# A feed-forward product done as seven block products where there were eight

## The edit

Each weight chunk (256 columns, 2048 rows) is seen as two by two blocks of 128 columns and 1024 rows, and the 768 tokens as two halves of 384. The four result blocks, which took eight block products of 8 matmuls each, are built from seven: VectorE forms four sums of weight blocks (S1 to S4, 128x1024 bfloat16 each) per chunk and four sums of the activation blocks (T1 to T4, 128x384 each); ScalarE copies a partial sum from one PSUM bank to another three times per chunk, where further products are accumulated on it, and copies one product (`rest`) to SBUF, from where VectorE adds it to two result blocks. In the first product ScalarE also takes the maximum of two blocks out of four. The first chunk of each group in the first product, and the last three chunks of all, keep the eight block products: 123 of the 128 chunks take seven. The inner features go in slabs of 2048 instead of halves of 4096, so the gated add to the residual is done four times per group instead of twice. The weight ring has 3 chunks in the feed-forward; before it grew to 6. The eight weight blocks of the last modulation vector are multiplied in the stage of the chunked gating, no longer in the feed-forward.

The core of the diff:

```diff
@@ -27,6 +29,7 @@
 NPK = _o
 
 TILES = ((0, 512), (512, 256))
+HALVES = ((0, HALF), (HALF, HALF))
...
+    a_raw, a_sum = [], []
+    for i in range(64):
+        o_ = HT + (i % 9) * 5376
+        a_raw.append(at(o_, [128, 2, GRP], BF16, "aT"))
+        a_sum.append({nm: at(o_ + 3072 + n * 768, [128, HALF], BF16, "aS") for n, nm in enumerate(("T1", "T2", "T4"))})
+        a_sum[i]["T3"] = a_raw[i][:, 0, HALF:GRP] if i < 56 else at(GY + (i % 8) * 3072, [128, HALF], BF16, "aS")[:, :]
...
+    slabs = [(g, s) for g in range(2) for s in range(4)]
+    stream = [("f1", 0, 0, q) for q in range(8)]
+    for n, (g, s) in enumerate(slabs):
+        if n < 7:
+            stream.append(("f1", *slabs[n + 1], 0))
+        stream += [("f2", g, s, q) for q in range(8 if n < 7 else 5)]
+        if n < 7:
+            stream += [("f1", *slabs[n + 1], q) for q in range(1, 8)]
+    place = {x: j for j, x in enumerate(stream)}
...
+    def bank_of(x, tile):
+        if plain(x):
+            return {"12": 2, "22": 3, "11": 4, "21": 5}[tile]
+        j = place[x] % 2
+        return {"11": j, "21": 2 + j, "12": 4 + j, "22": 6, "rest": 7}[tile]
...
+    def ablock(x, i, js):
+
+        w = wt[key_of(x)]
+        if x[0] == "f1":
+            return w[:, 8 * i:8 * i + 8, js * 128:(js + 1) * 128]
+        return w[:, :, :].rearrange("p (k i) f -> p i k f", i=2)[:, i, :, js * 128:(js + 1) * 128]
+
+    def aop(x, nm):
+
+        if nm[0] == "A":
+            return ablock(x, int(nm[2]) - 1, int(nm[1]) - 1)
+        if nm == "S3":
+            return ablock(x, 0, 1)
+        return wsum_b[nm][place[x] % 2][:, :, :]
...
+        def rows(x, an, bn, b, first):
+            for k in range(8):
+                i = E.matmul(ps(b, HALF), lhsT=aop(x, an)[:, k, :], rhs=bop(x, bn, k), start=first and k == 0, stop=k == 7,
+                             skip_group_check=not first)
+            return i
+
+        def raw_ready(x, tile):
+            if x[0] == "f2" and x[3] == 0:
+                fb, fu = bk.of(last_f1(x), tile)
+                E.wait_ge(bk.free[fb], fu)
+
+        def sum_ready(x, nm):
+            if x[0] == "f2" and x[3] == 0:
+                E.wait_ge(asum.h, asum.at(last_f1(x), nm))
+            if x[0] == "f1" and x[2:] == (0, 1):
+                E.wait_ge(hsum.h, hsum.at(x[1], nm))
...
+        def begin(x):
+            take(key_of(x))
+            b = open_bank(bank_of(x, "11"), x, "11")
+            raw_ready(x, "11")
+            rows(x, "A11", "11", b, True).then_inc(part_done.h, part_done.up(x, "P1"))
+
+        def begin_rest(x):
+            b = open_bank(7, x, "rest")
+            E.wait_ge(wsum.h, wsum.at(x, "S3"))
+            sum_ready(x, "T3")
+            rows(x, "S3", "T3", b, True).then_inc(bk.full[b], 1)
+
+        def quad(x):
+            nxt = next_quad(x)
+            if x == ALONE:
+                begin(x)
+                begin_rest(x)
+            b, _ = bk.take(bank_of(x, "21"), x, "21")
+            E.wait_ge(seeded.h, seeded.at(x, "21"))
+            E.wait_ge(wsum.h, wsum.at(x, "S2"))
+            sum_ready(x, "T2")
+            rows(x, "S2", "T2", b, False).then_inc(part_done.h, part_done.up(x, "P6"))
+            raw_ready(x, "21")
+            rows(x, "A12", "21", bank_of(x, "11"), False).then_inc(bk.full[bank_of(x, "11")], 1)
+            if nxt:
+                begin(nxt)
+            c, _ = bk.take(bank_of(x, "12"), x, "12")
+            E.wait_ge(seeded.h, seeded.at(x, "12"))
+            E.wait_ge(wsum.h, wsum.at(x, "S1"))
+            sum_ready(x, "T1")
+            rows(x, "S1", "T1", c, False).then_inc(part_done.h, part_done.up(x, "P5"))
+            if nxt:
+                begin_rest(nxt)
+            sum_ready(x, "T4")
+            rows(x, "A22", "T4", b, False).then_inc(bk.full[b], 1)
+            d, du = bk.take(6, x, "22")
+            E.wait_ge(bk.full[d], bk.of(x, "22")[1])
+            E.wait_ge(wsum.h, wsum.at(x, "S4"))
...
+        def quad_plain(x):
+            nxt = next_quad(x)
+            w = take(key_of(x))
+            E.wait_ge(h2_done.h, h2_done.at(x[1], 15, 1 if x[1] == 0 else 0))
+            for n, (tile, js, t) in enumerate((("12", 0, 1), ("22", 1, 1), ("11", 0, 0), ("21", 1, 0))):
+                b = open_bank(bank_of(x, tile), x, tile)
+                for c in range(16):
+                    i = E.matmul(ps(b, HALF), lhsT=w[:, c, js * 128:(js + 1) * 128], rhs=h2[x[1]][c][:, t * HALF:(t + 1) * HALF],
...
+        def square(x, tile):
+
+            i, t = int(tile[0]) - 1, int(tile[1]) - 1
+            a = a_index(x, x[3])
...
+            E.activation(out=a_raw[a][:, i, t * HALF:(t + 1) * HALF], in_=ps(b, HALF), func=AF.Square).then_inc(bk.free[b], 1)
+
+        def square_max(x, tile):
+            E.wait_ge(relu_done.h, relu_done.at(x, tile))
+            square(x, tile)
+
+        def max_square(x, tile):
+            b, u = bk.of(x, tile)
+            E.wait_ge(comb.h, comb.at(x, tile))
+            E.activation(out=ps(b, HALF), in_=ps(b, HALF), func=AF.Relu).then_inc(relu_act.h, relu_act.up(x, tile))
+            E.wait_ge(relu_act.h, relu_act.at(x, tile))
+            square(x, tile)
+
+        def copy_bank(x, frm, to, done):
+
+            E.wait_ge(part_done.h, part_done.at(x, done))
+            b = bank_open(x, to)
+            i = E.activation(out=ps(b, HALF), in_=ps(bank_of(x, frm), HALF), func=AF.Identity)
+            if to == "22":
+                i.then_inc(bk.full[b], 1)
+            else:
+                i.then_inc(seeded.h, seeded.up(x, to))
...
+        def copy_rest(x):
+            b = await_bank(x, "rest")
...
+            E.activation(out=rest[:, :], in_=ps(b, HALF), func=AF.Identity).then_inc(bk.free[b], 1)
...
+                square_max(x, "12")
+                square_max(x, "22")
...
+            if x == ALONE:
+                square_max(p, "12")
+                copy_bank(x, "11", "21", "P1")
+                copy_rest(x)
+            copy_bank(x, "21", "12", "P6")
+            if p[0] == "f1" and not plain(p) and x != ALONE:
+                square_max(p, "12")
+            elif p[0] == "f2" and p[2] == 3:
+                stat_y(p[1], *stat_order(p, "12"))
+            if nxt:
+                copy_bank(nxt, "11", "21", "P1")
+            if x[0] == "f1":
+                square_max(x, "11")
+            copy_bank(x, "12", "22", "P5")
+            if x[0] == "f1":
+                max_square(x, "22")
+                max_square(x, "21")
+            elif x[2] == 3:
+                for tile in ("11", "22", "21"):
+                    stat_y(g, *stat_order(x, tile))
+            if nxt:
+                copy_rest(nxt)
+            if x[:3] == STAT0[:3] and x[3] - STAT0[3] in (0, 1):
+                stat_tile("y0", x[3] - STAT0[3], HALVES)
+        stat_y(1, *stat_order(stream[-1], "12"))
...
+        def sums_first(x):
+
+            weights_in(x)
+            j = place[x] - 2
+            if j >= 0 and not plain(stream[j]):
+                E.wait_ge(part_done.h, part_done.at(stream[j], "P5"))
+            E.tensor_tensor(out=aop(x, "S1"), in0=ablock(x, 0, 1), in1=ablock(x, 1, 1), op=ALU.add).then_inc(wsum.h, wsum.up(x, "S1"))
+            E.wait_ge(wsum.h, wsum.at(x, "S1"))
+            E.tensor_tensor(out=aop(x, "S3"), in0=ablock(x, 0, 0), in1=ablock(x, 0, 1), op=ALU.subtract).then_inc(wsum.h, wsum.up(x, "S3"))
...
+        def sum_second(x):
+            p = before(x)
...
+            E.tensor_tensor(out=aop(x, "S2"), in0=aop(x, "S1"), in1=ablock(x, 0, 0), op=ALU.subtract).then_inc(wsum.h, wsum.up(x, "S2"))
+
+        def sum_fourth(x):
+            p = before(x)
...
+            E.tensor_tensor(out=aop(x, "S4"), in0=ablock(x, 1, 0), in1=aop(x, "S2"), op=ALU.subtract).then_inc(wsum.h, wsum.up(x, "S4"))
...
+        def token_sum(nm, sg, ev, done, out, raw):
...
+                done("12")
+                done("11")
...
+        def maximum(x, tile):
+            b = await_bank(x, tile)
+            E.tensor_scalar(out=ps(b, HALF), in0=ps(b, HALF), scalar1=0.0, scalar2=None, op0=ALU.max).then_inc(relu_done.h, relu_done.up(x, tile))
+
+        def add_rest(x, tile):
+
+            b = await_bank(x, tile)
+            rb, ru = bk.of(x, "rest")
+            E.wait_ge(bk.free[rb], ru)
+            E.tensor_tensor(out=ps(b, HALF), in0=ps(b, HALF), in1=rest[:, :], op=ALU.add).then_inc(comb.h, comb.up(x, tile))
...
+        def to_tokens(x, tile):
+
+            g, s, q = x[1:]
...
+                E.wait_ge(bk.free[pb], pu)
+            if tile in ("22", "21"):
+                rb, ru = bk.of(x, "rest")
+                E.wait_ge(bk.free[rb], ru)
+                for a, n_, e in parts:
+                    x_ = xA[:, f, a:a + n_]
+                    i = E.scalar_tensor_tensor(out=x_, in0=rest[:, a - o_:a - o_ + n_], scalar=ec(modT, 5, f, e), in1=x_, op0=ALU.mult, op1=ALU.add)
+                i.then_inc(rest_added.h, rest_added.up(x) if tile == "21" else rest_added.up(x, tile))
```

(271 more changed lines are left out.)

241 lines of the change are left out of this document (134 added, 107 removed).

## The computation

```python
D_MODEL = 2048
D_FF = 4 * D_MODEL
...
    h2 = _rmsnorm(x, p['norm2_g']) * (1.0 + scale2) + shift2
    ff = jnp.square(jax.nn.relu(h2 @ p['w_ff1'])) @ p['w_ff2']
    x = x + gate2 * ff
```

## Where the time went without the edit

| | before |
|---|---|
| time, median of 3 runs | 2191.37 us (2189.16 to 2192.14) |
| the profiled execution's own time | 2189.41 us |
| its span, slowest core | 2187.9 us |
| TensorE busy in the span | 2081.1 us (95%) |
| VectorE busy | 829.0 us (38%) |
| ScalarE busy | 572.5 us (26%) |
| granted TensorE clock, mean of a core | 0.972 to 0.976 |

### Profiler output for the unedited kernel

The page is one execution under the profiler, slowest core; times in us unless marked ns, Lnnn a source line. Parts: engine busy times, 40 slices in busy tenths (PEclk is TensorE's granted clock), DMA queues, the critical chain, the costliest instruction groups (busy, mean ns, idle before and its releaser), DMA issues.

```text
span 2187.9 us, 33998 instructions; the slowest of 8 cores (2182.8 to 2187.9 us)
## 1 busy us (share of the span) xinstructions
PE 2081.1 (95%) x13648; PEld 1259.2 (58%) x13648; DVE 829.0 (38%) x1167; ACT 572.5 (26%) x849; POOL 127.0 (6%) x243
## 2 busy tenths in 40 slices
PE   6766979999999999999999999999999999999997
PEld 5643435555655565665566666556565566666654
DVE  2454987988324585321111221214321111221215
ACT  3337877877111222110001111101111000111101
POOL 0001100000000000000000000000000000000000
PEclk9876989999999999999999999999999999999998
DMA  9988776677628986996555555556895555555543
GB/s 231 248 177 148 126 125 104 114 120 136 138 44 173 217 203 120 153 173 121 107 103 97 101 106 102 97 103 126 182 219 107 106 104 97 100 107 103 96 78 116
DMA packets 52714, 285.81 MB, mean 131 GB/s; under 512 B 6096, under 2 KB 9296, under 8 KB 26192
## 3 DMA queue, kind: packets, MB, share of 16 engines
q0 software_dynamic: 34416, 224.15, 58.1%
q1 hardware_dynamic: 18144, 59.48, 8.1%
HBM read 488.85 MB, written 18.89 MB: 232 GB/s over the span
## 4 chain that ended last, share of the span: by engine, by line
PE 89%; DMA 4%; DVE 4%; issue 2%; ACT 2%; DVEq 0%; SPq 0%; ACTq 0%; POOL 0%; POOLq 0%
PE ps L413 43%; PE ps L682 30%; PE ps L649 7%; PE ps L547 4%; PE ps L476 2%; DMA xso<-x_own 2%; DMA xso<-x_oth 1%; PE ps L434 1%; PE ps L538 1%; DMA w_ada<-w_ada 1%; DVE xA L1266 1%; PE ps L464 1%; DVE hT L1032 0%; DVE rso L1029 0%; DVE oxc L1056 0%
## 5 line engine op out<-in xcount | busy, mean ns | idle before, releaser
L413 PE MATMUL ps<-h2T,w_ff 128*128 128x512 bf16 (+1 forms) x4096 | 667.9, 326 | 0.0
L682 PE MATMUL ps<-aT,w_ff 128*128 128x512 bf16 (+1 forms) x4096 | 666.4, 326 | 0.0
L682 PEld LDWEIGHTS ps<-aT,w_ff 128*128 128x128 bf16 x4096 | 400.8, 98 | 265.3 <-issue 0.6
L413 PEld LDWEIGHTS ps<-h2T,w_ff 128*128 128x128 bf16 x4096 | 400.1, 98 | 264.5
L964 ACT ACTIVATE aT<-ps 128x512 bf16<-128x512 f32 (+1 forms) x256 | 125.0, 490 | 873.4 <-DVE ps L1301 873.4
L1301 DVE TENSOR_SCALAR ps<-ps 128x512 f32<-128x512 f32 (+1 forms) x256 | 144.4, 566 | 468.8 <-PE ps L413 468.8
L1317 DVE SCALAR_TENSOR_TENSOR xA<-ps,modT,xA 128x512 f32<-128x512 f32 (+1 forms) x128 | 78.8, 616 | 545.2 <-PE ps L682 545.2
L1351 POOL DMA_DIRECT2D w_ff<-w_ff x128 | 67.5, 528 | 1237.7 <-PE ps L413 582.1
L927 ACT ACTIVATE sq<-xA 128x512 f32<-128x512 f32 (+1 forms) x90 | 47.1, 523 | 341.2 <-DVE xA L1317 271.8
L476 PE MATMUL ps<-sqo,ones 128*128 128x256 f32 x320 | 83.7, 427 | 24.7 <-ACT sqo L747 24.7
L649 PE MATMUL ps<-gy,w_out 128*128 128x256 bf16 (+1 forms) x512 | 93.6, 326 | 0.8 <-DVE modT L1217 0.8
(11 more groups left out here) (136 smaller groups left out, 1398.8 us busy)
## 6 DMA issues: line engine op xcount, KB each, us to landing
w_ff<-w_ff POOLq DMA_DIRECT2D x128, 1024.0 KB, 8.7
w_ada<-w_ada POOLq DMA_DIRECT2D x48, 1024.0 KB, 15.0
w_out<-w_out POOLq DMA_DIRECT2D x16, 1024.0 KB, 16.5
xso<-x_own SPq DMA_DIRECT2D x6, 2048.0 KB, 19.7
xso<-x_oth SPq DMA_DIRECT2D x4, 2048.0 KB, 25.0
xA<-x_res SPq DMA_DIRECT2D x16, 384.0 KB, 20.0
xB<-x_res SPq DMA_DIRECT2D x16, 384.0 KB, 56.2
x1s<-xB SPq DMA_DIRECT2D x16, 384.0 KB, 5.8
```

What stands on the lines that cost most here:

```text
L413: i = E.matmul(ps(b)[:, at0:at0 + n], lhsT=lhs(c), rhs=rhs(c), start=c == 0, stop=c == 15)
L682: i = E.matmul(ps(b, n_), lhsT=w[:, k, :], rhs=aT[:, k, o_:o_ + n_], start=k == 0, stop=k == 31)
```

## On the chip

New time over old: 0.9581, so faster.

| | before | after |
|---|---|---|
| time, median | 2191.37 us | 2099.28 us |
| ratio of the times | | 0.9581, 95% interval 0.9568 to 0.9595 |
| span of the profiled execution | 2187.9 us | 2097.8 us |

The kernel is 92 us faster. Where several cores of an execution show a lower granted clock the execution takes longer, so times are compared here between executions, or cores, that show none of it.

The account below looks back on a forecast made before the run. The prediction took TensorE to bound the feed-forward; 2191 us less 160 us of dropped matmuls plus 24 us of losses gave 2055 us, between 2030 and 2110.

Parts of the forecast that it names:

- the dropped matmuls: Feed-forward, 123 chunks: each drops 8 of 64 matmuls; 984 × 0.163 = 160 us leave TensorE's critical path.
- the losses: Feed-forward: 24 us added to the sum, from VectorE's order holding up TensorE (15 to 20 us) and loads (about 5).
- The reserve of VectorE: Per chunk, under 9.1 us: VectorE needs 5.8 or 9.3 us in the first product, 6.3 or 8.8 in the second.
- its lower bound: First product: VectorE at 5.8 us per chunk, with weight and activation sums together at 3.5 us rather than 7.0.
- The strongest other side: Feed-forward: bfloat16 sums at the upper bound, VectorE paces every chunk at 10.5 us or more, end near 2220 us; slower 0.07.
- the feared case: First product: sums at the upper bound, so VectorE needs 9.3 us per chunk against TensorE's 9.1.
- VectorE's crowded phases: Second group's modulation, first group's statistics, activation sums and output rows: VectorE over budget, delaying TensorE's seeds, 15 to 20 us.
- late weights: Three-chunk weight ring: a load that takes 8.7 us has little reserve under other traffic, about 5 us lost.

## Afterwards

### Why the prediction was right: the dropped matmuls carry the gain, but the losses were nearly three times the estimate

**The main cause.** The kernel went from 2191.37 to 2099.28 us because 123 weight chunks each drop 8 of their 64 matmuls on the engine that paces them. The forecast was 984 matmuls at 0.163 us, 160 us off the path. With one product of each chunk computed twice, which puts the 984 matmuls back and leaves the rest of the change alone, the kernel took 2243.03 us: 143.8 us more. Of the missing 16 us, 13 are waits that the longer chunks take in: TensorE's waits from 800 us on add up to 54.2 us in the kernel after and to 41.1 us here. The same run prices all the rest of the change, sums, copies, slabs and traffic, at 52 us above the kernel before where the chunks keep their old length; in the kernel after it comes to about 70.

**The reserve of VectorE.** The forecast took VectorE at 5.8 us per 9.1 us chunk in the first product, near its lower bound. That held: bfloat16 sums of 1024 and 384 columns took 0.69 and 0.36 us. In the kernel after, five chunks of the first product and six of the second, both in stretches without other work (the columns are the length, then the busy time of TensorE's matmuls, its weight loads, VectorE, ScalarE and GpSimd with their instructions, the granted clock, the DMA share and GB/s):

```profile
1181.60:1227.10 45.50, 45.50 (x282) 27.40 (x281) 30.14 (x60) 22.69 (x51) 2.64 (x5) 1.00 0.65 117
1248.00:1302.60 54.60, 54.60 (x338) 32.88 (x337) 37.82 (x79) 11.49 (x24) 3.17 (x6) 1.00 0.65 116
```

VectorE is busy for 6.0 and 6.3 us per chunk of 9.1, and TensorE all the time. The slope between the two sizes is 0.52 ns a column, half the 1.04 ns of the float32 sums in the kernel before (683 and 417 ns for 512 and 256 columns). The Trainium skill ("VectorE: DVE Perf Modes", the perf-mode tier table) gives tensor_tensor twice the rate on bfloat16 in SBUF; the trace agrees.

**The strongest other side.** It was that slower sums would let VectorE pace every chunk, with an end near 2220 us. With three of the four weight sums computed twice, VectorE was busy 239.6 us longer and the kernel took 2147.69 us, 48 us more and still below the kernel before. So even that much VectorE work, about 8 us per chunk, did not turn the sign. The 9.3 us per chunk of the feared case was not run.

**The step that failed: the size of the losses.** The forecast added 24 us of losses, 2191 - 160 + 24 = 2055 us; 2099.28 us lies inside the range of 2030 to 2110 only because the range was wide above. From the two profiles, 160 us of matmuls became a span that is 90.1 us shorter. The losses of about 70 us, most of them terms that the forecast put at nothing, are these:

- The last modulation vector's blocks, not in the sum at all. Moved into the gating stage, they made it 14.1 us longer and left about 6 us free in the feed-forward: 8 us net. With these blocks left out the kernel took 2086.78 us, 12.5 us less.
- The tail, not in the sum either. From the first statistics product of the last norm to the end both kernels take 35 us (35.33 and 35.49), paced by VectorE's rows. Slabs of 2048 halve the last six 256-token tiles, so 8.9 us of products run under those rows instead of 17.6, and 8.7 us of the TensorE time that was saved comes back as a wait (11.6 us where it was 2.9). Slabs of 2048 inner features put alone into the kernel before made it 10 us slower, with the same 11.6 us wait.
- VectorE's crowded phases, estimated at 15 to 20 us. TensorE's waits there are 24.7 us: 12.0 for copies between banks, 6.5 of it before the second chunk, 9.9 for weight sums, 2.8 for other sums.
- Transfers, estimated at 5 us for late weights. Weights cost 2.8 us, but the residual of the second group cost 13.9 us: the second product starts after 2048 inner features instead of 4096, the reload waited behind all output stores, and VectorE's next weight sum stands behind the add that needs it. Reloaded block by block, that wait disappeared, but only 6.3 us were won: the DMA engines were 0.98 busy, and TensorE's waits for weights grew from 2.8 to 8.7 us.
- The clock behind the waits and the ends of the waits, not in the sum. TensorE's busy time in the feed-forward fell by 146.6 us (1322.77 to 1176.14) where 160 + 6 - 8.7 = 157 us were due. Of the remaining 11 us about 6 are the half clock: the three stretches at a granted clock of 0.50 that the last section shows are 12.3 us long together, and at that clock half of it is lost. About 4 are the waits' own: 24 waits of the stage each hold up the next start by some 0.16 us more than the idle time, since a group of eight is listed with 1.46 us where the next would start after 1.30. Both are estimates from these rows, and no run tested them by itself; about 1 us stays open.

Together 8 + 8.7 + 24.7 + 16.7 + 11 = 69 us, and 1.2 us before the last norm's first statistics make up the 70.

### What to carry to other kernels

Fewer products on the pacing engine are worth their full price only in chunks where the other engines' work also fits in order: count each engine's budget per chunk, and then every phase in which something else shares that budget. When the pacing engine's work shrinks or is cut into smaller slabs, look for what used to run under it, such as a closing chain on another engine or a reload that had a long time to land; these keep their length and come out as waits. When a wait names a cheap instruction, look at what that instruction's engine was waiting for just before it.

### What the runs showed of the hardware

A wait of TensorE can cost more than its length. In the kernel after, these are the stretches behind the waits of 6.51, 13.92 and 3.79 us (columns as above, the granted clock is the third number from the end):

```profile
866.46:870.50 4.04, 4.04 (x13) 1.87 (x14) 3.40 (x9) 1.75 (x4) 0.00 (x0) 0.50 0.01 2
...
1566.21:1570.00 3.79, 3.79 (x12) 1.73 (x13) 3.44 (x7) 0.96 (x2) 0.00 (x0) 0.50 0.96 300
...
1991.56:1996.00 4.44, 4.44 (x15) 2.07 (x16) 2.33 (x4) 0.49 (x1) 0.00 (x0) 0.50 0.59 122
```

Each shows a granted clock of 0.50, the 1.2 GHz level, for about 4 us, and eight matmuls take 2.72 us there instead of 1.46. The feed-forward's waits of 2.46 us and less in the same kernel were followed by groups of 1.46 us; but with the residual reloaded block by block, a wait of 2.07 us that came after shorter ones was followed by a group of 2.71 us, so the length of one wait does not tell. That the clock is halved after idle time is also in the Trainium skill ("TensorE: Matmul & The Clock Gate", Part 1), and the trace agrees.

ScalarE copies a partial sum of 384 columns from one PSUM bank to another in 0.476 us, 369 times in the kernel after. In the steady stretches these copies cost TensorE nothing: from 1140 to 1230 us it is busy for all 90.00 us, with starts 0.1625 us apart. Elsewhere in the feed-forward it waited 12.0 us for them.
